# Hybrid encoder block on 8 cores: identity and token gains carried in the first token transfer, steps reordered

## The chip, the cores and the metric

The kernel runs on all 8 cores of one Trainium2 chip. Core c computes 128 of the 1024 token rows (two request groups of 512 tokens). The metric is the time in device microseconds of the slowest core. The engines are TensorE (PE, with its weight loads as PEld), VectorE (DVE), ScalarE (ACT), GpSimd (POOL) and SyncE (SP), which issues every DMA.

## What is computed

```python
def trunk(x, mem, params):
    x = x + mixer_block(x, ...)      # RMSNorm, one input projection, windowed attention and Mamba-2 SSD, merge, output
    x = x + cross_attention(x, mem, ...)
    x = x + swiglu_ffn(x, ...)
    return rms_norm(x, norm_final)

def mixer_block(x, norm_mix, w_in, conv_w, conv_b, attn_sink, a_log, dt_bias, d_skip, ssm_norm, ...):
    u = rms_norm(x, norm_mix)
    q, k, v, z, xbc, dt_raw, gate_raw = jnp.split(u @ w_in, cuts, axis=-1)
    y_attn = windowed_gqa(q, k, v, attn_sink) @ w_br_attn
    y_ssm = ssd_branch(xbc, z, dt_raw, conv_w, conv_b, a_log, dt_bias, d_skip, ssm_norm) @ w_br_ssm
    gates = jax.nn.sigmoid(gate_raw)
    return (gates[..., :D_MODEL] * y_attn + gates[..., D_MODEL:] * y_ssm) @ w_out
```

D_MODEL is 1024, everything is float32, and the SSD branch has 4 groups of 8 heads, a centred convolution of 5 taps and a forward and a backward scan over chunks of 128 tokens. The memory has 256 tokens, the hidden layer of the FFN 2816 columns.

## The kernel before

Every product is made of three fp32r matmuls (lines 366, 369 and 370, helper `product`): a value is split into a high part and the rest, and high by high, high by rest and rest by high are summed in PSUM. Weights come as 100 units of 128 x 2048 floats (1 MB) from one stream. For each unit SP issues the load (`unit` in `sync_program`, L409), ACT writes the high part (`w.high`, L342, about 1.92 us), DVE replaces the unit in its slot by the rest (`w.low`, L348, about 2.29 us), and PE uses it for 2.9 us. There are five ring slots at first and more later; a load waits until PE has finished with the unit that held its slot (semaphore `w_used`), and three high parts are kept.

Nothing is scheduled by a compiler. Each engine has a program, written out by hand as a list of steps after the definitions (`sync_program`, `tensor_program`, `scalar_program`, `gpsimd_program`, `vector_program`), and runs it in that order. Steps of different engines are held together by counting semaphores, so a step that waits holds up everything behind it on its engine.

The work before the first weights: four transfers bring the token rows (`tokens(s)`, L412, 512 KB each, s is a slot of 128 tokens), and two small ones the 128 x 128 identity for transposes (`load_identity`, L445, 64 KB) and the token gains (`load_token_gain`, L451, 128 x 8 floats). ACT squares a slot (L1242), DVE scales it (L1974), PE turns it with the identity (`turn_tokens`, L785), and ACT and DVE split the turned rows (`high_tokens`, L1230, and `rest_tokens`, L1979, both with the gain). Then PE makes the projection for the group g, six tiles of channels (`project(g, i)`), `own_columns` for queries, z and gates.

The SSD branch for group g: ACT reads a tile (`read_tile`), POOL pads it (`pad`, L1853), DVE convolves it (`convolve`, L2065, four instructions), ACT applies silu (L1302), and PE turns it back (`conv_turn`, L724). The decays of all heads are summed once: PE `running_sums`, DVE `own_sums`, PE `turn_sums`, ACT `sum_decays` (L1230 into `expc`), DVE `running_sums` and `store_rows`; SP stores the sums to HBM (`store_sums`, L416) and loads them for each group g, spread over all partitions (`load_sums(g)`, L425, two transfers of 512 KB). Then POOL subtracts (`shift(g)`, L1862), DVE takes the minimum (`log_decay`, L2083), ACT the exponential. Chunks of other tokens are weighted on POOL (`weigh_others(g, a)`, L1891, a is 0 to 2) and multiplied on PE (`states(g, a)`, L680), then come `correlate` (L687) and `offsets` (L694). POOL also makes `weigh_own` (L1882) and `skip` (L1871). `finish_y` (L2118) and `gate_y` (L2125, L2129) on DVE end a group, PE turns it (`turn_y`, L614) and multiplies it by its branch weights (`branch(g, i)`).

Of the kernel before, what the change touches and what calls it, by code (L numbers as in the profile page):

```python
# [25 lines left out]
P = 128  # L26
# [6 lines left out]
D = 1024  # L33
KT = D // P
EPS = 1e-6
BANK = 512
HEADS, KVH, HD = 16, 4, 64
# [161 lines left out]
def open_core(nc, ctx):  # L199
# [46 lines left out]
    m.x_tm, m.sq, m.g_cols = r.take(SLOTS, D), r.take(2, D), r.take(KT)  # L246
# [53 lines left out]
resid_landed y_stored w_hi_ready w_lo_dve w_used part_done proj_read ident_landed g_cols_landed first_landed  # L300
# [81 lines left out]
def sync_program(sp, m, sem, landed, x_landed, dram):  # L382
# [28 lines left out]
    def tokens(s):  # L411
        sp.dma_start(m.x_tm[:, s], dram["x_all"][:, s * D:(s + 1) * D]).then_inc(x_landed[s], 16)  # L412
# [31 lines left out]
    def load_identity():  # L444
        sp.dma_start(m.con[:, 0:P], dram["con"][:, 0:P]).then_inc(sem["ident_landed"], 16)  # L445

    def load_constants():
        sp.dma_start(m.con[:, P:], dram["con"][:, P:]).then_inc(sem["con_landed"], 16)

    def load_token_gain():  # L450
        sp.dma_start(m.g_cols, dram["g_mix"]).then_inc(sem["g_cols_landed"], 16)  # L451
# [22 lines left out]
    load_identity()  # L474
# [3 lines left out]
    load_token_gain()  # L478
    tokens(3)
    unit("x", 0, 0)  # L480
    load_constants()
    load_rows()
    load_step_weights()
    load_taps()
    unit("x", 0, 1)
# [3 lines left out]
    unit("q", 1, 0)  # L489
    unit("bc", 0)  # L490
    unit("z", 0, 0)
    load_reach()
    unit("x", 1, 0)
    unit("z", 0, 1)
# [3 lines left out]
    load_sums(0)  # L498
    unit("z", 1, 0)
    unit("x", 2, 0)  # L500
    unit("z", 1, 1)
    load_sums(1)
    unit("wb", 0, 0)
    unit("wb", 0, 1)
    load_branch_gain()
    unit("bc", 2)
    unit("x", 2, 1)
    unit("z", 2, 0)
    unit("x", 3, 0)
    unit("z", 2, 1)  # L510
    unit("wb", 1, 0)
    load_sums(2)
    unit("wb", 1, 1)
    unit("x", 3, 1)
    unit("bc", 3)
    unit("z", 3, 0)
    unit("z", 3, 1)
    unit("k")
    unit("wb", 2, 0)
    unit("wb", 2, 1)  # L520
    load_sums(3)
    unit("v")
    unit("gate", 0, 0)
    unit("gate", 0, 1)
    unit("gate", 1, 1)
    unit("gate", 1, 0)
    unit("gate", 2, 0)
    unit("gate", 2, 1)
    unit("gate", 3, 0)
    unit("gate", 3, 1)  # L530
    load_memory_gain()
# [4 lines left out]
    unit("mk", 2)  # L536
    unit("mk", 1)
    unit("wa", 0)
    unit("wa", 1)
    unit("mk", 3)  # L540
    load_gain("g_cross", 0)
    unit("wa", 3)
    unit("wa", 2)
    unit("mv", 0)
    unit("wo", 1)
    unit("wo", 0)
    load_resid()
# [36 lines left out]
    unit("down", 5)
    unit("down", 7)
    unit("gu", 8, 0)
    unit("gu", 8, 1)
    unit("gu", 9, 0)
    unit("gu", 9, 1)
    unit("gu", 10, 0)  # L590
    unit("gu", 10, 1)
# [9 lines left out]
def tensor_program(pe, m, sem, w):  # L601
# [395 lines left out]
    project(0, 2)  # L997
    conv_turn(0, 0)
    turn_step_sizes()
# [4 lines left out]
    turn_query(0)  # L1004
    own_columns("q", 1, 1)
    project(0, 4)
    conv_turn(0, 1)
    turn_query(1)
    project(0, 5)
    running_sums()  # L1010
    conv_turn(0, 2)
    own_columns("z", 0, 0)
    conv_turn(0, 3)
    own_columns("z", 0, 1)
    turn_sums()
    conv_turn(0, 4)
    project(1, 0)
    states(0, 0)
    project(1, 1)
# [6 lines left out]
    project(1, 3)  # L1026
    conv_turn(1, 0)
    project(1, 4)
# [10 lines left out]
    project(2, 1)  # L1039
    states(1, 0)  # L1040
    branch(0, 0)
    states(1, 1)
    branch(0, 1)
    states(1, 2)
    correlate(1)
    offsets(1, 0)
    offsets(1, 1)
    project(2, 2)
    conv_turn(2, 0)
# [12 lines left out]
    project(3, 1)  # L1062
    states(2, 0)
    branch(1, 0)
    branch(1, 1)
    states(2, 1)
    states(2, 2)
# [5 lines left out]
    project(3, 3)  # L1073
    project(3, 4)
    conv_turn(3, 1)
# [5 lines left out]
    own_columns("z", 3, 1)  # L1081
    turn_y(2)
    conv_turn(3, 4)
    keys(0)
    keys(1)
    states(3, 0)
    branch(2, 0)
    correlate(3)
    states(3, 1)
    branch(2, 1)  # L1090
    values(0)
    values(1)
# [3 lines left out]
    offsets(3, 0)  # L1096
    offsets(3, 1)
    own_columns("gate", 1, 0)
    diagonal(3)
    own_columns("gate", 1, 1)  # L1100
# [17 lines left out]
    memory_keys(1, 0)  # L1118
    scores(1, 0)
    memory_keys(1, 1)  # L1120
    turn_probs(0, 0)
    turn_probs(0, 1)
    scores(1, 2)
    turn_probs(0, 2)
    scores(1, 4)
    memory_keys(2, 0)
    turn_probs(0, 3)
    memory_keys(2, 1)
    turn_probs(0, 4)
    scores(1, 6)  # L1130
# [95 lines left out]
def scalar_program(act, m, sem, w, x_landed):  # L1226
# [123 lines left out]
    def unit(*name):  # L1350
        w.high(act, U[name])
# [192 lines left out]
    unit("q", 0, 0)  # L1544
    unit("q", 0, 1)
    silu(0, 0)
    copy_step_rows()
    rates()
    read_turned(0, 0)
    read_tile(0, 2)  # L1550
# [3 lines left out]
    unit("q", 1, 1)  # L1554
    unit("bc", 0)
    read_query(0)
    silu(0, 1)
    read_query(1)
    unit("z", 0, 0)
    silu(0, 2)  # L1560
    read_tile(0, 4)
    unit("z", 0, 1)
    read_turned(0, 1)
    read_turned_query(0)
    read_tile(0, 5)
    silu(0, 3)
    unit("x", 1, 0)
    read_turned(0, 2)
    unit("x", 1, 1)
    read_turned(0, 3)  # L1570
    silu(0, 4)
    sum_decays()
    read_turned_query(1)
    unit("bc", 1)
    read_z(0)
    keep_own(0)
    read_turned(0, 4)
    read_tile(1, 0)
    read_states(0, 0)
    silu(0, 5)  # L1580
    read_states(0, 1)
    read_tile(1, 1)
    decay(0)
    read_tile(1, 2)
    unit("z", 1, 0)
    silu(1, 0)
    read_tile(1, 3)
    unit("z", 1, 1)
    silu(1, 1)
# [24 lines left out]
    read_states(1, 1)
    read_tile(2, 1)
    read_tile(2, 2)
    unit("z", 2, 0)
    unit("z", 2, 1)
    read_tile(2, 3)
    silu(2, 1)  # L1620
    read_turned(2, 0)
    read_turned(2, 1)
# [8 lines left out]
    silu(2, 4)  # L1631
    high_y(1)
    read_turned(2, 4)
    y_squares(1)
    read_z(2)
    unit("wb", 1, 1)
    read_tile(3, 0)
    read_tile(3, 1)
    unit("x", 3, 1)
    unit("bc", 3)  # L1640
    silu(2, 5)
    keep_own(2)
    decay(2)
    silu(3, 0)
    unit("z", 3, 0)
    read_states(2, 0)
# [1184 lines left out]
```

## Time and profile before

| what | us |
|---|---|
| median of the runs before | 546.16 (545.29 to 557.62) |
| the profiled execution, its own time | 540.93 |
| its span on the slowest core, core 1 | 539.1 |
| spans of the eight cores | 536.3 to 539.1 |

The profile is of one execution. Times in it count from the first instruction of its core; a line such as L366 is that of the kernel before. PE's granted clock is given as a share of full speed, 2.4 GHz; 0.5 is 1.2 GHz.

### The profile page before, as it was taken

To read this page: it belongs to the slowest core of one execution; us is meant where nothing else is said; L and a number is where in the kernel's file an instruction comes from. 1 tells how busy PE (TensorE), PEld (TensorE's weight loads), DVE (VectorE), ACT (ScalarE), POOL (GpSimd) and SP (SyncE) were. 2 spreads that over 40 slices of the span, in tenths; PEclk is the share of its full clock that TensorE was granted. 3 is DMA by queue.
4 is the path that set the end of the run, shared out by engine and by line. 5 is a ranking of instruction groups with operands and counts; after the bars stand their busy time and mean duration, and the time that the engine had idled before them with its cause. 6 is when DMAs were issued, how large, how long until landed. Compare 5 with 4: busy or idle time off the path is not lost.

```text
span 539.1 us, 6908 instructions; the slowest of 8 cores (536.3 to 539.1 us)
## 1 busy us (share of the span) xinstructions
PE 503.3 (93%) x2673; PEld 420.6 (78%) x2673; DVE 426.9 (79%) x459; ACT 349.0 (65%) x415; POOL 92.2 (17%) x122
## 2 busy tenths in 40 slices
PE   2899999978999799999999899999999989999995
PEld 2888786667778677888977689978889868888784
DVE  1787886899979968999987977367865588988995
ACT  3885684466845538456677767645667688777773
POOL 0112031743453431535100000000000000000000
PEclk9999999989999889999999999999999999999999
DMA  8952934549242746275699961188989899799961
GB/s 202 319 179 102 297 117 117 198 138 308 100 157 78 131 181 235 78 172 219 224 291 324 332 240 74 56 259 268 319 268 278 264 346 334 260 290 342 340 237 40
DMA packets 18672, 117.47 MB, mean 218 GB/s; under 512 B 2192, under 2 KB 2640, under 8 KB 5968
## 3 DMA queue, kind: packets, MB, share of 16 engines
q1 hardware_dynamic: 18640, 117.03, 67.1%
q8 instruction: 21, 0.34, 0.3%
q14 instruction: 11, 0.09, 0.1%
HBM read 116.47 MB, written 0.56 MB: 217 GB/s over the span
## 4 chain that ended last, share of the span: by engine, by line
PE 69%; DVE 12%; DMA 10%; ACT 4%; issue 3%; POOL 1%; SPq 0%; DVEq 0%; ACTq 0%
PE ps L366 20%; PE ps L370 19%; PE ps L369 19%; DVE work L2065 4%; DMA late<-w_all_dram 3%; DVE ring L348 2%; DMA work<-x_all_dram 2%; PE ps L854 2%; DMA late<-mem_dram 2%; DMA work<-sums_dram 2%; ACT w_hi L342 1%; PE ps L680 1%; DMA ring<-w_all_dram 1%; PE ps L839 1%; PE ps L694 1%
## 5 line engine op out<-in xcount | busy, mean ns | idle before, releaser
L348 DVE TENSOR_TENSOR ring<-ring,w_hi 128x2048 fp32r<-128x2048 f32 x69 | 158.2, 2299 | 21.9 <-ACT w_hi L342 21.5
L342 ACT ACTIVATE w_hi<-ring 128x2048 fp32r<-128x2048 f32 x69 | 132.2, 1920 | 42.4 <-PE ps L370 33.0
L366 PE MATMUL ps<-tokens,w_hi 128*128 128x512 f32 (+2 forms) x288 | 104.8, 364 | 5.9 <-DVE ring L348 3.4
L369 PE MATMUL ps<-tokens,w_hi 128*128 128x512 f32 (+2 forms) x288 | 100.3, 348 | 0.0
L370 PE MATMUL ps<-tokens,ring 128*128 128x512 f32 (+2 forms) x272 | 96.0, 353 | 0.0
L1230 ACT ACTIVATE work<-ps 128x512 f32<-128x512 f32 (+3 forms) x88 | 47.3, 553 | 66.9 <-PE ps L370 25.2
L2065 DVE SCALAR_TENSOR_TENSOR work<-work,taps,work 128x512 f32<-128x512 f32 (+1 forms) x96 | 79.0, 824 | 5.5 <-POOL work L1853 2.8
L366 PEld LDWEIGHTS ps<-tokens,w_hi 128*128 128x128 f32 x288 | 56.3, 195 | 15.3 <-issue 8.9
L366 PE MATMUL ps<-w_hi,work 128*128 128x512 f32 x164 | 65.7, 400 | 1.8 <-DVE work L1963 1.8
L370 PE MATMUL ps<-w_hi,work 128*128 128x512 f32 x164 | 64.5, 393 | 0.0
L369 PEld LDWEIGHTS ps<-tokens,w_hi 128*128 128x128 f32 x288 | 56.3, 196 | 7.5 <-issue 1.2
L1853 POOL TENSOR_TENSOR work<-work,con 128x6 f32<-128x6 f32 (+1 forms) x88 | 41.2, 497 | 109.3 <-ACT work L1230 109.3
L370 PEld LDWEIGHTS ps<-tokens,ring 128*128 128x128 f32 x272 | 53.1, 195 | 6.7
L366 PE MATMUL ps<-w_hi,tokens 128*128 128x256 f32 (+1 forms) x168 | 57.9, 344 | 0.0
L370 PE MATMUL ps<-w_hi,tokens 128*128 128x256 f32 (+1 forms) x168 | 56.3, 335 | 0.0
L369 PE MATMUL ps<-ring,tokens 128*128 128x512 f32 (+1 forms) x136 | 47.0, 346 | 0.0
L366 PEld LDWEIGHTS ps<-w_hi,work 128*128 128x128 f32 x164 | 30.8, 188 | 9.1 <-DVE work L1963 2.3
L370 PEld LDWEIGHTS ps<-w_hi,work 128*128 128x128 f32 x164 | 30.8, 188 | 7.0
L348 DVE TENSOR_TENSOR late<-late,w_hi 128x2048 fp32r<-128x2048 f32 x14 | 32.0, 2288 | 4.6 <-ACT w_hi L342 4.6
L370 PEld LDWEIGHTS ps<-w_hi,tokens 128*128 128x128 f32 x168 | 31.6, 188 | 3.6
L366 PEld LDWEIGHTS ps<-w_hi,tokens 128*128 128x128 f32 x168 | 31.7, 189 | 3.4 <-issue 0.5
L342 ACT ACTIVATE w_hi<-late 128x2048 fp32r<-128x2048 f32 x14 | 27.0, 1926 | 9.3 <-PE ps L370 7.5
(208 smaller groups left out, 842.3 us busy)
## 6 DMA issues: line engine op xcount, KB each, us to landing
ring<-w_all_dram SPq DMA_DIRECT2D x69, 1024.0 KB, 8.1
late<-w_all_dram SPq DMA_DIRECT2D x14, 1024.0 KB, 11.4
tokens<-w_all_dram SPq DMA_DIRECT2D x11, 1024.0 KB, 14.4
work<-sums_dram SPq DMA_DIRECT2D x8, 512.0 KB, 7.9
work<-w_all_dram SPq DMA_DIRECT2D x4, 1024.0 KB, 15.0
work<-x_all_dram SPq DMA_DIRECT2D x4, 512.0 KB, 8.8
ring<-w_all_dram SPq DMA_DIRECT2D x2, 512.0 KB, 9.9
late<-g_ssm_dram SPq DMA_DIRECT2D x1, 1024.0 KB, 9.4
```

The lines of the kernel that those rows point to most:

```text
L342: act.activation(m.w_hi[:, u % NR_HI], m.raw[SLOT[u]], ACT.Copy).then_inc(sem["w_hi_ready"], 1)
L348: dve.tensor_tensor(m.w_lo[SLOT[u]], m.raw[SLOT[u]], m.w_hi[:, u % NR_HI].bitcast(F32), ALU.subtract).then_inc(sem["w_lo_dve"], 1)
L366: mm = pe.matmul(out, l_hi, r_hi, start=start, stop=False)
L369: pe.matmul(out, l_hi, r_lo, start=False, stop=False)
L370: return pe.matmul(out, l_lo, r_hi, start=False, stop=stop)
L680: mm = pe.matmul(ps[:, 6 if a else 5], m.b_tm[:, OTHERS[a]], m.xs[:, OTHERS[a]], start=a < 2, stop=a != 1)
L694: pe.matmul(ps[:, 7 - a], m.conv_c, m.states[:, a], start=True, stop=True).then_inc(sem["off_done"], 1)
L839: mm = pe.transpose(ps[:, 6 + n % 2, i * P:(i + 1) * P], m.s_att[:, it, h, kb * P:(kb + 1) * P], ident)
L854: mm = pe.matmul(ps[:, 1, i * HD:(i + 1) * HD], m.pt[:, (3 * i + kb) // 4, c * P:(c + 1) * P], m.v_att[:, kb, g * HD:(g + 1) * HD], start= ...
L1230: act.activation(out, src, func, scale=scale).then_inc(sem[signal], 1)
L1853: pool.tensor_tensor(dst, src, mask, ALU.mult).then_inc(sem["padded"], 1)
L2065: dve.scalar_tensor_tensor(dst, src, m.taps[:, c:c + 1], dst, ALU.mult, ALU.add).then_inc(sem["conv_step"], 1)
```

## The change

The token array in HBM gets 136 more columns in front: the identity (128) and the gains (8). The first token transfer brings rows of 1160 floats (580 KB) and the other three bring 1024 as before; `load_identity` and `load_token_gain` are gone. The gains are used where they land. The identity is copied by a new DVE step, `place_identity`, into the place it had, and PE's first transposes wait for that copy. The file's lists of steps are in another order on all five engines. No other instruction is added or taken away.

```diff
+FRONT = P + KT
...
-    m.x_tm, m.sq, m.g_cols = r.take(SLOTS, D), r.take(2, D), r.take(KT)
+    m.x_front, m.sq = r.take(FRONT + SLOTS * D), r.take(2, D)
+    m.x_tm = m.x_front[:, FRONT:].rearrange("p (s d) -> p s d", s=SLOTS)
+    m.g_cols = m.x_front[:, P:FRONT]
...
     def tokens(s):
-        sp.dma_start(m.x_tm[:, s], dram["x_all"][:, s * D:(s + 1) * D]).then_inc(x_landed[s], 16)
+        c = slice(FRONT + s * D if s else 0, FRONT + (s + 1) * D)
+        sp.dma_start(m.x_front[:, c], dram["x_all"][:, c]).then_inc(x_landed[s], 16)
...
-            pe.wait_ge(sem["ident_landed"], 16)
+            pe.wait_ge(sem["ident_ready"], 1)
...
-        if half == 0 and kt == 0:
-            act.wait_ge(sem["g_cols_landed"], 16)
...
+    def place_identity():
+        dve.wait_ge(x_landed[0], 16)
+        dve.tensor_copy(m.con[:, 0:P], m.x_front[:, 0:P]).then_inc(sem["ident_ready"], 1)
...
     token_mean(0)
     scale_tokens(0)
+    place_identity()
     token_mean(1)
...
@@ tensor_program @@
     conv_turn(0, 0)
-    turn_step_sizes()
...
     own_columns("q", 1, 0)
-    turn_query(0)
     own_columns("q", 1, 1)
...
     project(1, 0)
+    project(1, 1)
     states(0, 0)
-    project(1, 1)
     states(0, 1)
     correlate(0)
...
@@ gpsimd_program @@
     weigh_others(0, 0)
+    skip(0)
     weigh_others(0, 1)
-    weigh_others(0, 2)
     shift(0)
     pad(1, 0)
-    skip(0)
+    weigh_others(0, 2)
+    weigh_own(0)
     pad(1, 1)
-    weigh_own(0)
...
@@ vector_program @@
     gate_y(0)
+    log_decay(1)
     unit("wb", 0, 0)
-    log_decay(1)
     convolve(1, 5)
...
```

SP's queue at its head, before and after. The rows are DMA issues; `work_0_83` is the token area, `con` holds the identity in its first 128 columns, `ring_0_49` is the first weight slot.

```order
L412 DMA work_0_83<-x_all_dram 128x1024
L445 DMA con<-con_dram 128x128
L412 DMA work_0_83<-x_all_dram 128x1024
L388 DMA ring_0_49<-w_all_dram 128x1024
L412 DMA work_0_83<-x_all_dram 128x1024
L451 DMA work_2_85<-g_mix_dram 128x8
L412 DMA work_0_83<-x_all_dram 128x1024
L409 DMA ring_0_49<-w_all_dram 128x1024
```

```order
L416 DMA work_0_83<-x_all_dram 128x1160
L416 DMA work_0_83<-x_all_dram 128x1024
L391 DMA ring_0_49<-w_all_dram 128x1024
L416 DMA work_0_83<-x_all_dram 128x1024
L412 DMA ring_0_49<-w_all_dram 128x1024
L416 DMA work_0_83<-x_all_dram 128x1024
```

The second transfer of tokens stands one issue earlier, the third one as well, and the second half of the first unit has gone ahead of the fourth.

POOL's queue from the first `weigh_others` (L1891 before, L1885 after) to the first `weigh_own` (L1882, now L1876), before and after. L1862, now L1856, is `shift(0)`, the one that waits for the sums to land; L1853, now L1847, is `pad`, four instructions; L1871, now L1865, is `skip(0)`.

```order
L1891 TENSOR_TENSOR work_102<-work_102,win 128x512 x3
L1862 TENSOR_TENSOR work_107<-work_107,sums 128x1024
L1853 TENSOR_TENSOR work_100<-work_100,con 128x3x2
L1853 TENSOR_TENSOR work_100<-work_100,con 128x2
L1853 TENSOR_TENSOR work_100<-work_100,con 128x3x2
L1853 TENSOR_TENSOR work_100<-work_100,con 128x2
L1871 TENSOR_TENSOR y<-work_103,rows 128x512
```

```order
L1885 TENSOR_TENSOR work_101<-work_101,win 128x512
L1865 TENSOR_TENSOR y<-work_102,rows 128x512
L1885 TENSOR_TENSOR work_101<-work_101,win 128x512
L1856 TENSOR_TENSOR work_106<-work_106,sums 128x1024
L1847 TENSOR_TENSOR work_99<-work_99,con 128x3x2
L1847 TENSOR_TENSOR work_99<-work_99,con 128x2
L1847 TENSOR_TENSOR work_99<-work_99,con 128x3x2
L1847 TENSOR_TENSOR work_99<-work_99,con 128x2
L1885 TENSOR_TENSOR work_101<-work_101,win 128x512
```

The third `weigh_others(0, 2)` has moved from ahead of `shift(0)` to behind it and behind `pad(1, 0)`. On PE `states(0, 2)` stands where it did, after `offsets(0, 0)` and ahead of `project(1, 2)`, and waits for it (`xw_ready`).

SP's queue around the second `load_sums`, before and after. L425, now L429, are its two transfers; ring slot 0 is the unit `wb 0 0`, slot 1 is `wb 0 1`, and L384 into `late` is the gain of the branch.

```order
L409 DMA ring_2_51<-w_all_dram 128x2048 [waits w_used]
L409 DMA ring_4_53<-w_all_dram 128x2048 [waits w_used]
L409 DMA ring_3_52<-w_all_dram 128x2048 [waits w_used]
L425 DMA work_24_107<-sums_dram 128x1024 [waits m_ready,sums_stored]
L425 DMA work_24_107<-sums_dram 128x1024
L409 DMA ring_0_49<-w_all_dram 128x2048 [waits w_used]
L409 DMA ring_1_50<-w_all_dram 128x2048 [waits w_used]
L384 DMA late_0_59<-g_ssm_dram 128x2048
```

```order
L412 DMA ring_3_52<-w_all_dram 128x2048 [waits w_used]
L412 DMA ring_2_51<-w_all_dram 128x2048 [waits w_used]
L412 DMA ring_4_53<-w_all_dram 128x2048 [waits w_used]
L412 DMA ring_1_50<-w_all_dram 128x2048 [waits w_used]
L429 DMA work_23_106<-sums_dram 128x1024 [waits m_ready,sums_stored]
L429 DMA work_23_106<-sums_dram 128x1024
L412 DMA ring_0_49<-w_all_dram 128x2048 [waits w_used]
```

The load of `wb 0 1` into slot 1, which waits until PE has finished `project(1, 5)`, now stands ahead of the two sums transfers; the branch gain has gone far ahead, behind `unit x 1 0`.

## Rows read from the trace of the kernel before

**Rows 1.** Page, part 1: busy us of each engine, share of the span.

```profile
PE 503.3 (93%) x2673; PEld 420.6 (78%) x2673; DVE 426.9 (79%) x459; ACT 349.0 (65%) x415; POOL 92.2 (17%) x122
```

**Rows 2.** Waits of PE: who waited for whom, us in total, times, longest.

```profile
PE ps L785 <- DVE work L1974: 9.6, 2, 7.8
PE ps L724 <- ACT work L1302: 4.1, 1, 4.1
PE ps L366 <- DVE ring L348: 3.4, 3, 1.7
```

**Rows 3.** Timeline of SP, start and length in us: the two issues removed.

```profile
1.18 0.41 SPq L445 DMA_DIRECT2D con<-con_dram  x1
...
3.05 1.71 SPq L451 DMA_DIRECT2D work<-g_mix_dram  x1
```

**Rows 4.** Chain that ended last, at the start: start, length, what.

```profile
2.58 11.07 DMA work<-x_all_dram
```

**Rows 5.** DMA issues: KB each, median us from issue to landing.

```profile
con<-con_dram SPq DMA_DIRECT2D x1, 64.0 KB, 4.1
...
work<-g_mix_dram SPq DMA_DIRECT2D x1, 4.0 KB, 10.8
```

**Rows 6.** Timeline of ACT, start, length, in brackets the idle time before.

```profile
5.14 1.06 ACT L1242 ACTIVATE work<-work 128x1024 f32<-128x1024 f32 x1 [2.91 <-DMA work<-x_all_dram]
```

**Rows 7.** Timeline of PE, the transpose of the queries.

```profile
56.71 0.33 PE L793 MATMUL ps<-con,work 128*128 128x128 f32 x1 [0.55 <-ACT work L1230]
```

**Rows 8.** Chain that ended last, the way of the sums to POOL.

```profile
79.44 0.31 ACT expc L1230
...
84.86 9.16 DMA work<-sums_dram
94.09 1.91 POOL work L1862
```

**Rows 9.** Timeline of POOL: weigh_others, and pad(1, 0).

```profile
80.12 3.08 POOL L1891 TENSOR_TENSOR work<-work,win 128x512 f32<-128x512 f32 x3 [7.81 <-DVE win L2038]
...
95.94 1.01 POOL L1853 TENSOR_TENSOR work<-work,con 128x6 f32<-128x6 f32 x4
```

**Rows 10.** Timeline of PE: offsets(0, 0) and conv_turn(1, 0).

```profile
92.62 1.02 PE L694 MATMUL ps<-work,work 128*128 128x512 f32 x2
...
110.61 1.11 PE L724 MATMUL ps<-con,work 128*128 128x128 f32 x4 [4.11 <-ACT work L1302]
```

**Rows 11.** Windows: busy us of PE, PEld, DVE, ACT, POOL; granted clock, DMA share, GB/s.

```profile
100.00:150.00 50.00, 44.15 (x213) 35.59 (x212) 48.01 (x52) 32.49 (x40) 21.79 (x24) 0.97 0.48 162
```

**Rows 12.** DMA issues of 113 to 114 us: load_sums(1).

```profile
work<-sums_dram SPq DMA_DIRECT2D x2, 512.0 KB, 5.8
```

**Rows 13.** DMA issues of 230 to 234 us: load_sums(3), right behind a weight unit.

```profile
work<-sums_dram SPq DMA_DIRECT2D x2, 512.0 KB, 10.3
```

**Rows 14.** Timeline of DVE: log_decay(1).

```profile
135.29 2.18 DVE L2083 SCALAR_TENSOR_TENSOR work<-work,sums 128x128 f32<-128x128 f32 x8
```

**Rows 15.** Timeline of PE: turn_y(1) and project(3, 0).

```profile
183.73 0.44 PE L614 MATMUL ps<-con,work 128*128 128x128 f32 x2 [1.58 <-DVE work L2129]
...
186.02 0.77 PE L366 MATMUL ps<-tokens,w_hi 128*128 128x512 f32 x1 [1.20 <-DVE ring L348]
```

**Rows 16.** Windows after it, columns as in rows 11.

```profile
185.10:191.90 6.80, 5.88 (x14) 4.71 (x15) 5.01 (x9) 2.81 (x5) 3.50 (x1) 0.50 1.01 275
```

**Rows 17.** Timeline of PE on core 4: project(2, 0), attention_branch(0).

```profile
125.23 0.48 PE L366 MATMUL ps<-tokens,w_hi 128*128 128x512 f32 x1 [2.64 <-DVE ring L348]
...
354.11 0.50 PE L366 MATMUL ps<-w_hi,o_hi 128*128 128x512 f32 x1 [0.41 <-DVE o_lo L1963]
```

**Rows 18.** Timeline of PE on core 1: the same two places.

```profile
131.27 0.47 PE L366 MATMUL ps<-tokens,w_hi 128*128 128x512 f32 x1 [1.74 <-DVE ring L348]
...
353.99 0.50 PE L366 MATMUL ps<-w_hi,o_hi 128*128 128x512 f32 x1 [0.42 <-DVE o_lo L1963]
```

**Rows 19.** Windows in the second half, columns as in rows 11.

```profile
400.00:450.00 50.00, 47.17 (x279) 40.66 (x278) 32.76 (x29) 35.43 (x40) 0.00 (x0) 1.00 0.97 304
```

**Rows 20.** Timeline of ACT in the FFN.

```profile
496.43 1.93 ACT L342 ACTIVATE w_hi<-late 128x2048 fp32r<-128x2048 f32 x1 [1.80 <-DMA late<-w_all_dram]
```

More of the change, by code:

```diff
@@ L483, in sync_program @@
     load_step_weights()
+    unit("x", 0, 1)
+    unit("q", 1, 0)
     load_taps()
-    unit("x", 0, 1)
     unit("q", 0, 1)
@@ L1014, in tensor_program @@
     own_columns("z", 0, 1)
+    turn_query(0)
+    conv_turn(0, 4)
     turn_sums()
-    conv_turn(0, 4)
+    turn_query(1)
     project(1, 0)
+    project(1, 1)
     states(0, 0)
-    project(1, 1)
     states(0, 1)
@@ L1039, in tensor_program @@
     project(2, 1)
+    branch(0, 0)
+    branch(0, 1)
     states(1, 0)
-    branch(0, 0)
     states(1, 1)
-    branch(0, 1)
     states(1, 2)
+    offsets(1, 0)
     correlate(1)
-    offsets(1, 0)
     offsets(1, 1)
+    conv_turn(2, 0)
     project(2, 2)
-    conv_turn(2, 0)
     project(2, 3)
@@ L1086, in tensor_program @@
     states(3, 0)
+    states(3, 1)
     branch(2, 0)
     correlate(3)
-    states(3, 1)
     branch(2, 1)
     values(0)
+    offsets(3, 0)
     values(1)
@@ L1095, in tensor_program @@
     own_columns("gate", 0, 1)
-    offsets(3, 0)
     offsets(3, 1)
     own_columns("gate", 1, 0)
+    own_columns("gate", 1, 1)
     diagonal(3)
-    own_columns("gate", 1, 1)
     own_columns("gate", 2, 0)
@@ L1554, in scalar_program @@
     unit("q", 1, 1)
+    read_turned(0, 0)
     unit("bc", 0)
+    silu(0, 1)
     read_query(0)
-    silu(0, 1)
-    read_query(1)
     unit("z", 0, 0)
     silu(0, 2)
+    read_query(1)
+    unit("z", 0, 1)
     read_tile(0, 4)
-    unit("z", 0, 1)
     read_turned(0, 1)
-    read_turned_query(0)
-    read_tile(0, 5)
-    silu(0, 3)
     unit("x", 1, 0)
     read_turned(0, 2)
+    silu(0, 3)
+    read_tile(0, 5)
     unit("x", 1, 1)
@@ L1631, in scalar_program @@
     silu(2, 4)
+    read_turned(2, 4)
+    keep_own(2)
+    unit("wb", 1, 1)
+    read_z(2)
     high_y(1)
-    read_turned(2, 4)
+    read_tile(3, 0)
     y_squares(1)
-    read_z(2)
-    unit("wb", 1, 1)
-    read_tile(3, 0)
     read_tile(3, 1)
+    silu(2, 5)
+    read_states(2, 0)
     unit("x", 3, 1)
+    read_states(2, 1)
+    silu(3, 0)
+    decay(2)
     unit("bc", 3)
[L1641 to L1644, printed above, removed]
     unit("z", 3, 0)
-    read_states(2, 0)
-    read_states(2, 1)
     read_tile(3, 2)
     read_turned(3, 0)
+    silu(3, 1)
     read_tile(3, 3)
-    silu(3, 1)
     silu(3, 2)
@@ L1655, in scalar_program @@
     read_turned(3, 1)
+    silu(3, 3)
     unit("k")
-    silu(3, 3)
     read_turned(3, 2)
+    read_tile(3, 5)
     silu(3, 4)
-    read_tile(3, 5)
     unit("wb", 2, 0)
@@ L1670, in scalar_program @@
     silu(3, 5)
+    unit("gate", 0, 0)
+    y_squares(2)
     read_key(1)
-    keep_own(3)
-    y_squares(2)
-    unit("gate", 0, 0)
     unit("gate", 0, 1)
     decay(3)
+    keep_own(3)
     read_value(0)
+    unit("gate", 1, 0)
+    unit("gate", 1, 1)
+    read_states(3, 1)
     read_value(1)
-    unit("gate", 1, 0)
-    read_states(3, 1)
-    unit("gate", 1, 1)
     unit("gate", 2, 0)
@@ L1684, in scalar_program @@
     read_gate(0)
+    unit("gate", 3, 0)
     read_gate(1)
-    unit("gate", 3, 0)
     y_squares(3)
@@ L1724, in scalar_program @@
     read_probs(1, 3)
+    unit("wa", 2)
     read_probs(1, 4)
@@ L1929, in gpsimd_program @@
     weigh_others(2, 1)
+    weigh_others(2, 2)
     shift(2)
@@ L2518, in vector_program @@
     read_score(7)
+    unit("mk", 2)
     maxima(0, 1)
```

373 lines of the change are left out of this document (182 added, 191 removed).

## The prediction

> **What bounds the kernel now.** I read the page's busy times first. PE is busy 503.3 us of a span of 539.1 [rows 1], so all that an order of steps can give back is the 35.8 us in which PE stands. Then the waits of PE. The greatest, 9.6 us, is for the first two token slots; then come 4.1 us for ACT's silu and 3.4 us for DVE's rest parts of weights [rows 2]. Third, the windows. From 100 to 150 us DVE is busy 48.01 us of 50 and PE 44.15 [rows 11]: there DVE is the bound, and PE's waits are what is left over. Last, the chain of work that ended last, for what feeds DVE there: ACT's exponential of the decays at 79.44, the store and the load of the sums, landed at 84.86 + 9.16 = 94.02, and POOL's `shift(0)` at 94.09 [rows 8]. In the second half the DMA engines are busy 97% [rows 19] and once ACT waits 1.80 us for a weight unit [rows 20], so there the queue of loads is nearly a bound of its own.
>
> **The change part by part.** The sum is made against the profiled execution, 540.93 us, of which 539.1 is the span and 1.8 lies around it. The median of the runs shown is 5.2 us above it (546.16); I add the difference that I find to the median.
>
> (a) The first transfers. Two issues go, of 0.41 and 1.71 us on SP [rows 3]. The first only stood ahead of the second token slot, so that and what follows is issued 0.41 us earlier. The other stood ahead of the fourth slot and lets it and the weights be issued some 2 us earlier, but nothing on the path waits for these. The bytes are the same: the 64 KB of the identity move into the first slot, 512 KB to 580 KB. That one took 5.14 - 0.74 = 4.4 us from issue to use (SP starts at 0.74; ACT's square at 5.14) [rows 6]; 13% more may delay it by up to 0.6 us. The path goes through the third slot, landed at 2.58 + 11.07 = 13.65 [rows 4], with the same bytes ahead of it as before. So the start gives between -0.6 (the removed issue and a little) and +0.6 us (the longer first slot, passed on in full). I take -0.3, nearer to the issue, since the third slot decides. The new DVE copy is an eighth of the token scaling, some 0.2 us; it delays the first transposes, but these wait for the second slot next [rows 2], and that wait hides it. If the second slot came with the first, the copy would cost its 0.2 us.
>
> On this the Trainium skill, page "DMA: Bandwidth & Descriptors", section "Rules for kernel authors", says that many small transfers should be joined, as under 64 KB one mostly pays overhead, and its section on the anatomy of a DMA puts the fixed part at about 2 us. Taken as a cost of each transfer on the path, that would make this part -4 us, a median of 541 to 542. The rows speak against it: the identity landed at 1.18 + 4.1 = 5.3, 0.2 us behind the first slot, and the gains at 3.05 + 10.8 = 13.85, 0.2 us behind the third [rows 4 to 6]. The transfers overlap.
>
> (b) The way of the sums. `turn_query(0)` no longer stands between the queries, where PE waited 0.55 us for ACT [rows 7]. On SP `unit z 0 1` no longer waits behind `unit x 1 0`, and on ACT the silu of tile 4 comes earlier. I lined up ACT's steps with their durations: silu(0, 4) moves from 77.4 to about 76, the exponential from 79.44 [rows 8] to about 78. Then `store_rows` and the landing of the sums are 1 to 1.6 us earlier, and DVE's unbroken stretch of 96 to 131 us with it. I take -1.3, bounds -2 and 0.
>
> (c) A new wait of PE. `weigh_others(0, 2)` takes 3.08 / 3 = 1.03 us [rows 9] and now stands behind `shift(0)` and `pad(1, 0)`. These end 1.91 and 1.01 us after the sums have landed [rows 8, 9]; with (b), at 94.0 - 1.3 + 1.9 + 1.0 + 1.0 = 96.6. PE has done `offsets(0, 0)` by about 92.5 [rows 10] and waits for `states(0, 2)` some 4 us, with `project(1, 2)` and the rest of PE's program behind it. Before, PE waited 4.11 us at `conv_turn(1, 0)` [rows 10], since DVE's convolution was late. That later wait now goes: `project(1, 4)` stands ahead of the turn, and PE arrives 4 us later. DVE, the bound here, has the same steps between `shift(0)` and `unit x 2 0`. So the new wait takes the place of the old: 0 us. If DVE should wait for a tile of PE's delayed `project(1, 2)`, up to 2 us are lost.
>
> (d) The second load of the sums. `unit wb 0 1` now stands ahead of it and waits for `project(1, 5)`, which ends at about 120 us instead of the issue at 113 before. Landing took 5.8 us alone [rows 12], and 10.3 where a weight unit is just ahead [rows 13]; so the sums land at 130 to 131 and `shift(1)` ends 2 us later, 132.5. `log_decay(1)`, 2.18 us, started at 135.29 [rows 14], but DVE now wants it ahead of `unit wb 0 0`, at about 132. DVE waits 0.5 to 2 us. What is behind it is the rest parts for `branch(0, ...)`, the last tile and so `correlate(1)`. I take +0.8 on the path.
>
> (e) PE at 184 us. It waited 1.58 us and 1.20 us for DVE [rows 15] and was then granted half the clock for 6.8 us [rows 16], 1.2 instead of 2.4 GHz: 3.4 us lost. In the new order PE spends its waits earlier (it comes to `turn_y(1)` about 1 us later relative to DVE), so less is waited there. I take half of the clock's price, -1.7, bounds -3.4 (the low stretch is gone) and +3.4 (another low stretch, from (c) or (d), comes on top of the present ones).
>
> (f) The second half. SP's order of the loads is new, and some units come up to 2 us later than ACT took them before (`gu 2 1`, `gu 3 0`), by counting places in a queue that delivers one unit in 3.1 us. A unit has about 1.3 us of slack between ACT and PE. I take +0.5, bounds 0 and 3. All other moves in this half (ACT's reads, DVE's rest parts by one place) stand beside PE's work, of which 48 us in 50 are busy; without that cover each would cost at most one of DVE's 2.3 us.
>
> Sum: -0.3 - 1.3 + 0 + 0.8 - 1.7 + 0.5 = -2.0 us, so 538.9 us for a profiled execution and 544.2 as a median.
>
> **The rivals.** Absorbed: the gain of the first part is lost again before the end. Core 4 began `project(2, 0)` 6.04 us ahead of core 1 (125.23 against 131.27) and was 0.12 us behind it at the attention branch (354.11 against 353.99) [rows 17, 18]. An early core meets the waits and low clocks of the middle that a late one doesn't. Against it: the change can move every core. Time: 546, as before.
>
> Slower: the new wait of (c). It is a wait of 4 us on every core in a stretch that had PE unbroken up to 106 us. If PE is granted the low clock after it for as long as in [rows 16], 6.8 us, that is 3.4 us lost on `project(1, 2)` and `project(1, 3)`; tiles reach DVE late, DVE idles, and with (d) in full (+2) and the present losses at 184 us kept, the sum is -0.3 - 1.3 + 3.4 + 2 + 0.5 = +4.3, a median of 550.5. It decides from the point where DVE waits for `read_tile(1, 2)`, that is where PE ends `project(1, 2)` after about 104.5 us. For it speaks that PE took the low clock after its wait of 4.11 us too (0.97 as a mean of the window) [rows 11]; against it, that this old low stretch goes with the old wait.
>
> The Trainium skill, page "TensorE: Matmul & The Clock Gate", part on the HAM clock gate, has the clock follow how busy the PE has been recently. By that the wait of (c) has its low stretch for certain, and the rival's 550.5 hangs on whether DVE can cover it; the rows agree in so far as each low stretch here follows waits of PE.
>
> The low clocks go: if in (e) both waits shrink to nothing, the term is -3.4 and the start gives all of its -0.6; with (b) at -1.6 and (f) at 0 the sum is about -5 and the median 541.
>
> The change does what it says in (a) but nothing else counts: then 546 too, and it is held within the first rival.
>
> **How the numbers follow.** I give my forecast 0.45, the absorbed gain 0.2, the slower one 0.2, the gone low clocks 0.15. The predicted time is that of the forecast, 544.2. The range reaches to both outer cases and a little past them, for the bounds of (a) to (f): 539.5 to 551. A measurement of this kernel tells about 2% (11 us) from no change: 535.2 and 557.1. No case reaches these; beyond them I leave 0.05 for several low stretches less and 0.04 for more of them, or loads of the second half late by their bounds.
>
> **What would show it.** In the profile of the changed kernel: the third token slot's square on ACT at 13.2 to 13.6; `shift(0)` on POOL at 92 to 93.2; PE waiting 3 to 5 us for POOL's `weigh_others` near 93 us and not at `conv_turn(1, 0)`; POOL or DVE waiting for the sums near 131; waits before `project(3, 0)` of less than 1.5 us in all; PE waiting at most 1 us for late weights in the FFN. The prediction is wrong if `shift(0)` is not earlier, if DVE has gaps between 96 and 130 us, or if the second half loses more than 2 us to loads.

## The result and the profile after

The changed kernel takes 548.22 us as a median of 18 runs, the kernel before 544.78 us as a median of 18 (the three runs shown ahead of the prediction had 546.16). The ratio is 1.0059, with an interval of 1.0044 to 1.0075: 3 us slower. I had forecast 2 us faster. The time lies in my range (539.5 to 551.0), but the sign was wrong.

The cores tell more than the slowest of them. Spans and granted clocks of the profiled execution, whose own time is 545.54 us:

```profile
core 0: 530.9 us, clock 0.991
core 1: 543.8 us, clock 0.984
core 2: 532.0 us, clock 0.987
core 3: 542.1 us, clock 0.980
core 4: 538.2 us, clock 0.991
core 5: 542.7 us, clock 0.982
core 6: 538.0 us, clock 0.983
core 7: 542.6 us, clock 0.988
```

Before, they lay between 536.3 and 539.1. Core 0 is now 6 us earlier than before and core 1 is 5 us later. So each kernel below has three numbers: the ratio of its time to the kernel before, the mean span of its cores, and their standard deviation. In many runs one or more pairs of cores had a mean clock under 0.97: means and deviations leave such pairs out, a ratio compares runs without them, and where none could be compared the table says "none", or "not usable" where those compared had such pairs too. The ± is the error of the mean, from drawing whole runs anew; the error of a deviation, found likewise, is at most 0.2 us for before, changed, e1, e7 and e8, and 0.5 for e3. The "e" numbers are the experiments below.

| kernel | ratio (95%) | cores | mean span, us | deviation, us |
|---|---|---|---|---|
| before | 1 | 342 | 538.7 ± 0.1 | 2.4 |
| changed | 1.0059 (1.0044 to 1.0075) | 136 | 539.4 ± 0.3 | 4.9 |
| e1 changed, late order as before | 1.006 (0.9989 to 1.0132) | 80 | 537.1 ± 0.4 | 4.2 |
| e2 before, late order new | 1.0069 (1.0033 to 1.0105) | 58 | 541.5 ± 0.4 | 3.4 |
| e3 changed, POOL as before | none | 26 | 539.3 ± 1.0 | 5.5 |
| e4, e11, e15 before, first transfer widened | 1.0257 (1.0199 to 1.0315), not usable | 56 | 538.0 ± 0.3 | 3.0 |
| e5 before, late loads new, SP alone | 1.0079 (1.0027 to 1.0131) | 46 | 541.9 ± 0.1 | 2.9 |
| e6 before, late order new but SP's | 1.0012 (0.9986 to 1.0037) | 84 | 539.0 ± 0.2 | 2.2 |
| e7 changed, second sums as before | 1.0045 (1.0007 to 1.0083) | 74 | 539.2 ± 0.3 | 3.7 |
| e8 changed, e1 and e7 together | 1.000 (0.9983 to 1.0017) | 82 | 538.0 ± 0.2 | 2.6 |
| e9 before, loads of the cross attention new | 1.0068 (1.0011 to 1.0126), not usable | 34 | 540.2 ± 0.5 | 3.4 |
| e10 before, loads of the FFN new | none | 20 | 539.6 ± 0.3 | 2.7 |
| e12, e16 as e8, POOL as before | none | 44 | 537.8 ± 0.4 | 3.0 |
| e13 before, unit wq 2 late | none | 8 | 540.0 | 3.1 |
| e14 changed, unit wq 2 early | 0.9774 (0.9598 to 0.9951), not usable | 36 | 537.6 ± 0.5 | 4.7 |

The deviation counts because the time is that of the slowest of eight cores. Where all eight cores counted, the slowest span was 542.1 us as a mean of 19 runs before and 546.0 of 16 after, 3.9 apart; the means of the cores are only 0.7 apart. The rest, 3.2, is spread.

The busy times on core 1, against [rows 1]:

```profile
PE 506.9 (93%) x2673; PEld 421.3 (77%) x2673; DVE 424.7 (78%) x460; ACT 348.5 (64%) x415; POOL 93.4 (17%) x122
```

PE stands 36.9 us where it stood 35.8. Its waits, against [rows 2] (whom it waited for, us in total, times, longest):

```profile
PE ps L781 <- DVE con L1962: 10.4, 1, 10.4
PE ps L676 <- POOL work L1885: 3.4, 1, 3.4
PE ps L369 <- DVE ring L351: 3.3, 4, 2.0
...
PE ps L977 <- DVE work L2322: 1.9, 2, 1.3
```

The first is the identity's copy at the start, in place of the scaling of the tokens. The second is the new wait for `weigh_others(0, 2)`; the 4.1 us for silu are gone. The last is new: `turn_hidden` in the FFN, where PE had waited 0.2 us before.

The way of the sums, in the chain that ended last on core 1 (start, length, what), against [rows 8]:

```profile
83.78 8.65 DMA work<-sums_dram
92.50 1.89 POOL work L1856
94.39 0.96 POOL work L1847 x4
95.36 1.12 POOL work L1885
96.52 1.89 PE ps L676 x2
```

`shift(0)` starts at 92.50 instead of 94.09, and behind it stand `pad(1, 0)`, `weigh_others(0, 2)` and PE, as the prediction had it. The chain didn't lead from POOL to PE here before. PE's timeline at that place, first core 1, then core 0:

```profile
96.52 1.89 PE L676 MATMUL ps<-work,work 128*128 128x512 f32 x2 [3.36 <-POOL work L1885]
...
91.52 1.12 PE L676 MATMUL ps<-work,work 128*128 128x512 f32 x2 [0.47 <-POOL work L1885]
```

On core 0 POOL waited 1.56 us for the sums, on core 1 4.21 (timeline of POOL, cores 0 and 1):

```profile
87.50 1.90 POOL L1856 TENSOR_TENSOR work<-work,sums 128x1024 f32<-128x1024 f32 x1 [1.56 <-DMA work<-sums_dram]
...
92.50 1.89 POOL L1856 TENSOR_TENSOR work<-work,sums 128x1024 f32<-128x1024 f32 x1 [4.21 <-DMA work<-sums_dram]
```

The second sums do it again. DVE's `log_decay(1)` on cores 0, 1 and 4, against [rows 14]:

```profile
126.71 2.18 DVE L2081 SCALAR_TENSOR_TENSOR work<-work,sums 128x128 f32<-128x128 f32 x8
...
133.22 2.96 DVE L2081 SCALAR_TENSOR_TENSOR work<-work,sums 128x128 f32<-128x128 f32 x8 [1.98 <-POOL work L1856]
...
133.22 2.95 DVE L2081 SCALAR_TENSOR_TENSOR work<-work,sums 128x128 f32<-128x128 f32 x8 [4.07 <-POOL work L1856]
```

Cores 0, 2 and 6 don't wait there, the other five 2.0 to 4.1 us. The two transfers of `load_sums(1)` took 6.1 to 10.7 us from issue to landing, by core, where they had taken 4.7 to 6.3 before. PE on core 4 then waits 3.75 us at `project(2, 1)`:

```profile
137.62 0.50 PE L369 MATMUL ps<-tokens,w_hi 128*128 128x512 f32 x1 [3.75 <-ACT zs L1226]
```

In the second half ACT waits for loads that before came in time (timeline of ACT on core 1: units gu 2 1, down 3 and gu 6 0). Before, its waits for loads there were 1.25, 1.80 [rows 20] and 0.83 us, all after 485 us:

```profile
451.82 1.92 ACT L345 ACTIVATE w_hi<-tokens 128x2048 fp32r<-128x2048 f32 x1 [2.07 <-DMA tokens<-w_all_dram]
...
480.63 1.92 ACT L345 ACTIVATE w_hi<-ring 128x2048 fp32r<-128x2048 f32 x1 [1.26 <-DMA ring<-w_all_dram]
484.23 1.92 ACT L345 ACTIVATE w_hi<-tokens 128x2048 fp32r<-128x2048 f32 x1 [1.68 <-DMA tokens<-w_all_dram]
```

### The profile page after: what moved, and what is told of

The parts are those of the page before. It is cut to its first block, busy times and chain, and to the rows that moved or that the text cites. A ratio compares the mean times of both kernels' runs of the same rounds, so it can differ in the third digit from the quotient of the medians.

```text
span 543.8 us, 6908 instructions; the slowest of 8 cores (530.9 to 543.8 us)
## 1 busy us (share of the span) xinstructions
PE 506.9 (93%) x2673; PEld 421.3 (77%) x2673; DVE 424.7 (78%) x460; ACT 348.5 (64%) x415; POOL 93.4 (17%) x122
## 4 chain that ended last, share of the span: by engine, by line
PE 62%; DMA 17%; DVE 7%; issue 6%; ACT 6%; POOL 1%; SPq 1%; ACTq 0%; DVEq 0%; POOLq 0%
PE ps L369 18%; PE ps L373 17%; PE ps L372 17%; DMA tokens<-w_all_dram 6%; DMA ring<-w_all_dram 5%; ACT w_hi L345 3%; DMA late<-mem_dram 2%; DMA late<-w_all_dram 2%; PE ps L850 2%; DMA work<-sums_dram 2%; DVE ring L351 1%; ACT work L1226 1%; PE ps L676 1%; PE ps L690 1%; PE ps L835 1%
## 5 line engine op out<-in xcount | busy, mean ns | idle before, releaser
L351 DVE TENSOR_TENSOR ring<-ring,w_hi 128x2048 fp32r<-128x2048 f32 x69 | 160.5, 2332 | 26.5 <-ACT w_hi L345 26.1
L2063 DVE SCALAR_TENSOR_TENSOR work<-work,taps,work 128x512 f32<-128x512 f32 (+1 forms) x96 | 74.5, 777 | 4.6 <-POOL work L1847 1.9
L1847 POOL TENSOR_TENSOR work<-work,con 128x6 f32<-128x6 f32 (+1 forms) x88 | 39.0, 472 | 107.0 <-ACT work L1226 107.0
```

Of the source, the lines that this page charges most:

```text
L351: dve.tensor_tensor(m.w_lo[SLOT[u]], m.raw[SLOT[u]], m.w_hi[:, u % NR_HI].bitcast(F32), ALU.subtract).then_inc(sem["w_lo_dve"], 1)
L1847: pool.tensor_tensor(dst, src, mask, ALU.mult).then_inc(sem["padded"], 1)
L2063: dve.scalar_tensor_tensor(dst, src, m.taps[:, c:c + 1], dst, ALU.mult, ALU.add).then_inc(sem["conv_step"], 1)
```

## The experiments

The prediction's sum had one small term for the second half, from the attention branch on. The two profiles raised two theories: the late loads cost more (theory 1), or the cores' spread made in the first half sets the time (theory 2).

### The late order: e1, e2, e5, e6

e1 takes the changed kernel and gives SP, PE, ACT and DVE their old order from the attention branch on; e2 takes the kernel before and gives them the new one. SP's part of e2 and the whole edit of e5 (the first lines; the FFN's follow in the same way):

```diff
     unit("wo", 3)
-    unit("wq", 0)
     unit("mv", 1)
+    unit("wq", 0)
     unit("wq", 1)
-    unit("wq", 2)
     unit("wq", 3)
+    unit("mv", 2)
     unit("mv", 3)
+    unit("wq", 2)
...
```

> The changed kernel, with the order of the kernel before from the attention branch on (SP from the load of the residual on, ACT from the split of the attended rows, DVE from the first value unit of the memory). Theory 1, the order of the loads in the second half costs it: PE's steps from the attention branch to the end take about 176 us on every core as before (they took 178 us as a mean over the cores in the changed kernel, 181 on core 5), no wait in the FFN, and the time falls by 2 to 4 us against the changed kernel, to 544 to 546 where the kernel before has 544.8. Theory 2, the spread between the cores that the first half makes (slowest 4.9 us behind the mean) sets the time and the late half is innocent: it stays at 547 to 549, with cores apart by 8 us or more at the end.

> The kernel before, with the changed order only from the attention branch on. Theory 1: slower than before by 2 to 3 us (547 to 548), with waits of PE in the FFN at the transposes of hidden tiles 1 and 5 on most cores. Theory 2: the cores arrive together, so no core is short of loads: within 0.7 us of the kernel before.

e2 settles theory 1: the late order alone makes the kernel before 0.69% slower and its cores 2.8 us later. e1 takes it off again: 2.3 us less as a mean, 1.6 us ahead of before. But its time isn't seen to fall below before (1.006, an interval that takes in 1), for its cores are 4.2 us apart. Both theories hold a part. The profiles say the same stage by stage. From PE's start at `attention_branch(0)` (the place of [rows 17, 18]) to the end of the span the eight cores take 185.0 us as a mean before, 187.1 in the changed kernel and 185.0 in e1. e5 and e6 split the late order between SP and the rest.

> The kernel before, in which only SP's order of the loads from the load of the residual on is that of the changed kernel; PE, ACT, DVE and POOL keep theirs. Theory 1a, the late loads cost it (wq 2, gu 2 1 and gu 6 0 land 12 to 17 us later in SP's new queue): as much slower as the whole late order, a ratio to before of 1.005 to 1.008, with waits of PE at the third product of the cross queries and in the FFN. Theory 1b, the order of the steps on ACT and DVE costs it: within 0.2% of before.

> The complement: the kernel before with the changed order from the attention branch on of PE, ACT and DVE, and SP's old order. Theory 1a: within 0.2% of before, no wait of PE over 0.3 us at the third product of the cross queries. Theory 1b: 0.4 to 0.7% slower.

SP's order is nearly all of it: 1.0079 against 1.0012, 3.2 us against 0.3 as means, and 188.1 against 185.7 us from the attention branch to the end. The timelines of ACT and PE on core 0 of e5 show how it goes at the unit wq 2:

```profile
393.79 1.92 ACT L342 ACTIVATE w_hi<-late 128x2048 fp32r<-128x2048 f32 x1 [3.12 <-DMA late<-w_all_dram]
...
398.68 0.50 PE L366 MATMUL ps<-w_hi,work 128*128 128x512 f32 x1 [1.21 <-DVE work L1963]
```

Behind that unit ACT has the split of the second turned half, so PE waits for DVE's rest of it. Before, ACT waited 0.90 us there, for PE. Near 440 us, after two waits of 1.4 and 0.8 us ahead of the FFN that were there before, PE is granted 1.2 GHz for 3.4 us on cores 0, 4, 5 and 6, which costs 1.7 us each; in the profile of before no core had that. Windows of core 0 of e5, then of core 4 of e6 (columns as in [rows 11]):

```profile
440.50:443.90 3.40, 3.40 (x9) 2.63 (x10) 2.67 (x3) 2.25 (x3) 0.00 (x0) 0.50 0.96 311
...
437.50:440.90 3.40, 3.02 (x7) 2.44 (x8) 3.12 (x3) 3.37 (x4) 0.00 (x0) 0.50 1.02 330
```

That the late unit's wait makes this low stretch is not shown. e6 has the old loads and no such wait, and two of its cores have the stretch; cores 1, 2 and 7 of e5 waited 1.61, 1.85 and 1.18 us and haven't. In the profiles of before, changed, e1, e2, e5 to e9 and e14 a low stretch at this place came on 14 of the 30 cores whose PE had waited over 0.6 us at the third product of the cross queries, and on 6 of the other 50. So the wait may make it likelier.

### Which of the late loads: e9, e10, e13, e14

e9 has the new order of SP up to the unit gu 0 0 only, e10 from down 1 on only.

> The kernel before, with SP's new order only from the load of the residual to the unit gu 0 0 (the cross attention's loads: wq 2 behind mv 2 and mv 3, mv 1 ahead of wq 0). Theory 1c, the late unit wq 2 and the low clock that follows PE's wait for it cost most: PE waits 0.5 to 1.8 us at the third product of the cross queries, four or five cores in eight have a low clock near 439 us, the cores are 2 us later as a mean, ratio 1.004 to 1.006. Rival 1d, the order of the FFN's loads costs it: ratio 1.000 to 1.002 here.

> The kernel before, with SP's new order only from the unit down 1 on (gu 2 1, gu 3 0, gu 6 0 late). Theory 1c: PE waits about 0.6 us for them as a mean, ratio 1.001 to 1.003. Rival 1d: 1.005 to 1.008, with no wait at the cross queries.

1.5 ± 0.5 and 0.9 ± 0.3 us as means of the cores; together 2.4, by few cores, where e5 has 3.2. Neither part is the whole: the expectation's 1c and 1d are both half right. e9's PE waited 0.67 to 2.37 us at the third product of the cross queries, on all cores. Then one unit alone, in (e13) and out (e14):

```diff
     unit("wq", 1)
-    unit("wq", 2)
     unit("wq", 3)
     unit("mv", 3)
+    unit("wq", 2)
```

> The kernel before with one line moved in SP's program: the unit wq 2 behind mv 3 instead of behind wq 1. Theory 1e, this one unit is the cost of the cross part: it lands 6 to 10 us later, PE waits 0.5 to 1.5 us at the third product of the cross queries, about half of the cores have a low clock near 439 us, and the cores' mean is 1 to 2 us above before. Rival 1f: the slack covers it and the other moves of e9 (mv 1, gu 0 1, the gain) are needed too: mean within 0.5 us, no wait.

> The changed kernel with the unit wq 2 moved back behind wq 1, nothing else. Theory 1e: no wait of PE at the third product of the cross queries, the cores' mean 1 to 2 us below the changed kernel's 539.4, ratio to before 1.002 to 1.004. Rival 1f: as the changed kernel, 1.006, with PE waiting there or at the next product.

e14's PE has no wait over 0.3 us at that product, so the wait is the late unit's. What it costs is less clear. e14's cores are 1.8 ± 0.6 us ahead of the changed kernel's, but the kernel before, measured beside e14, had 537.1 us there, by only six cores, so e14 may be as far behind it as the changed kernel is. By the profiles the removal saves 0.5 us: the 240 matmuls of PE around the cross queries take 44.3 us as before, on six cores of e14, against 44.8 in the changed kernel. The loss in the FFN stays. So theory 1e is not shown. e13 is inconclusive: eight cores, and in its profile only one core waits over 0.2 us. Its mv 2 is still behind, so the unit had less ahead of it than in e9.

### The spread: e3, e7, e8

e3 puts `weigh_others(0, 2)` ahead of `shift(0)` again in the changed kernel; e7 undoes the moves around the second sums.

```diff
@@ gpsimd_program, e3 @@
     weigh_others(0, 0)
-    skip(0)
     weigh_others(0, 1)
+    weigh_others(0, 2)
     shift(0)
     pad(1, 0)
-    weigh_others(0, 2)
-    weigh_own(0)
+    skip(0)
     pad(1, 1)
+    weigh_own(0)
```

```diff
@@ sync_program, e7 @@
-    unit("wb", 0, 1)
     load_sums(1)
+    unit("wb", 0, 1)
     unit("wb", 0, 0)
@@ vector_program, e7 @@
-    log_decay(1)
     unit("wb", 0, 0)
+    log_decay(1)
```

> The changed kernel, with POOL's steps up to pad(1, 1) in the order of the kernel before, weigh_others(0, 2) ahead of shift(0). Theory 2a, the wait of PE at states(0, 2), which differs from core to core with the landing of the sums (0.0 to 3.4 us and more), makes the cores drift apart: PE has no wait there, the cores are within 3 us of each other at the attention branch, and the time falls by 2 us or more. Rival: the wait only goes back to conv_turn(1, 0) or to DVE's parts, the cores drift as before and the time is within 1 us of the changed kernel's 548.

PE's wait at `states(0, 2)` went to `conv_turn(1, 0)`, 2.5 to 4.0 us, and the cores are as far apart as in the changed kernel (5.5 against 4.9). Theory 2a falls; the rival is right as to waits and spread, and its time is not told.

> The changed kernel with two swaps undone: SP issues load_sums(1) ahead of the unit wb 0 1, and DVE does log_decay(1) behind the unit wb 0 0. Theory 3, DVE's wait for the second sums (0.0 to 4.1 us, different on each core) drives the cores apart: PE's wait at project(2, 1) falls from 1.1 us as a mean to under 0.3, the cores' spans have a standard deviation of 3 us instead of 4.9, and the time falls by 1 to 2.5 us against the changed kernel. Rival: the differences come from the landing of the first sums and from the start, and the clock; deviation and time as in the changed kernel.

> Both: the late order of the kernel before and the two swaps of the second sums undone, in the changed kernel. Theories 1 and 3 together: the gain of the first half (1.4 us as a mean of the cores) is kept and the cores stay together, so the time is 1 to 2 us below the kernel before. If theory 3 is wrong: as with the late order alone, 0.2 to 0.4% above before.

In e7 `load_sums(1)` is issued at 108 to 113 us on the eight cores instead of 115 to 121, and DVE doesn't wait for it on any core. Core 0 of e7:

```profile
131.31 2.29 DVE L351 TENSOR_TENSOR ring<-ring,w_hi 128x2048 fp32r<-128x2048 f32 x1
133.51 2.19 DVE L2081 SCALAR_TENSOR_TENSOR work<-work,sums 128x128 f32<-128x128 f32 x8
```

All cores now wait the same 1.3 us, at `project(2, 0)`. The deviation falls from 4.9 to 3.7 us, and from 4.2 to 2.6 with the old late order (e1 to e8). The mean doesn't fall. The slowest span does, where all eight cores counted: 544.4 in e7 against 546.0 in the changed kernel, 541.4 in e8 against 544.8 in e1, over 6, 16, 6 and 4 runs. The ratios alone would not show it, for their intervals overlap. e8 comes out at the kernel before, 1.000, not below it as I expected: its mean is 0.7 us ahead, its deviation 0.2 above. That is no version that beats both.

The place can be read in the profiles. The start of one and the same matmul of PE lies this far apart between the first and the last core, before and after the wait at `project(2, 1)`, that is near 132 and near 161 us:

| kernel | near 132 us | near 161 us |
|---|---|---|
| before | 4.5 | 4.5 |
| changed | 6.0 | 9.5 |
| e1 | 3.3 | 8.1 |
| e7 | 5.7 | 5.7 |
| e8 | 5.1 | 5.1 |

So the second sums' wait opens 3.5 to 4.8 us there, and with the two swaps undone nothing opens. The late loads add to it: in the changed kernel the distance goes from 10.3 us near 308 us to 12.8 near 498, in the kernel before it stays at 2.8. With both undone (e8) the deviation is that of before within its error, 2.6 against 2.4.

### The steps (a) and (c): e4, e11, e15, e12, e16

e4, e11 and e15 are one kernel, the kernel before with the first transfer widened, the identity copied and the small transfers gone. e12 and e16 are e8 with e3's POOL.

> The kernel before with the first transfer widened, the identity copied by DVE, and nothing else moved (SP's head without the two small transfers). My prediction for this part: -0.3 us (bounds -0.6 and +0.6), 544.5. Rival, by the trace of the changed kernel: the first slot lands later on half of the cores (PE's first transpose at 10.1 to 10.4 us instead of 7.2 to 8.2) and the delay of 0.5 us as a mean at the step sizes is passed on: 545.3, up to 1 us slower.

> The same kernel as in e4, since few of its runs had all cores at full clock: the first transfer widened, nothing else moved. My prediction: -0.3 us (-0.6 to +0.6), ratio 0.999 to 1.001. Rival: the late first slot on half of the cores is passed on, ratio 1.001 to 1.002.

> The kernel of e4 and e11 again, for a time with all cores at full clock: my prediction 0.999 to 1.001; rival 1.001 to 1.002.

> The kernel of e8 (changed kernel with the late order and the second sums as before), and POOL's steps up to pad(1, 1) in the order of before: weigh_others(0, 2) ahead of shift(0). By my step (c), 0 us: PE's wait of 3 to 4 us goes from states(0, 2) to conv_turn(1, 0), and the ratio to before stays within 0.2% of e8's 1.000. Rival, the new wait of PE costs: 0.3 to 0.6% faster than e8. Rival, POOL's order has a gain of its own (shift(0) about 1 us later here behind the third weigh_others): 0.2% slower or more, with DVE's log_decay(0) later.

> The kernel of e12 again, for the same reason. Step (c), 0 us: ratio within 0.2% of e8's 1.000. Rivals: 0.3 to 0.6% faster (the new wait costs), or 0.2% and more slower (POOL's order has a gain of its own).

The cores give 538.0 ± 0.3 for the first, against 538.7. But e4, e11 and e15 were measured on three chips, and against the kernel before on the same one they are 0.2, -1.1 and 0.6 us off, each ± 0.5: no loss of 1 us shows, and the sign stays open. The second gives 537.8 ± 0.4 against e8's 538.0: no cost of PE's new wait shows, as (c) said. Whether 0.2% lies in either stays open.

## Why the prediction was wrong

The step that failed is (f), "I take +0.5, bounds 0 and 3". The late loads measured +3.2 us as a mean of the cores (e5), and e2, with all engines' late steps, +2.8. The mechanism was named, the size was wrong. I counted places in the queue for gu 2 1 and gu 3 0 and left out two units with more to lose: wq 2, moved behind mv 3, for which ACT waited 3.1 us on core 0 of e5; and gu 6 0, which before landed at 466.8 us and was taken by ACT at 478.4, and now landed at 484.2 with ACT waiting for it. I also priced only waits and left the clock out, though I had used it in (e): a low stretch near 440 us cost half of e5's cores 1.7 us. The upper bound of the term was about right. In the changed kernel itself the late order cost less, 2.3 us by the means (539.4 against e1's 537.1) and 2.1 by the profiles (187.1 against 185.0). With the first part's -1.6 (below) that is the +0.7 by which the mean of the cores rose.

The second fault is not a term but what I summed. I followed core 1 and took its sum for the kernel's. (d) read "DVE waits 0.5 to 2 us"; by the cores it was 0, 0, 0, 2.0, 2.5, 2.7, 3.2 and 4.1. Such a wait costs the mean little, and the slowest of eight much: of the 3.9 us between the slowest spans, 3.2 are spread, some of it made by the late loads too. Nothing in the sum or the range stood for it.

The other steps, on core 1 unless said:

- (a) -0.3, bounds -0.6 and 0.6: within about 1 us of nothing (e4, e11, e15). The first slot's square came at 7.66 instead of 5.14 [rows 6], far outside my 0.6 us, and the third slot's at 11.70 instead of 13.67, where I had said 13.2 to 13.6. PE's step sizes came 0.9 us later there (32.35 against 31.40) and no later as a mean over the profiles, 30.5 us on 88 cores with the change and on 56 without. The rule of the Trainium skill ("DMA: Bandwidth & Descriptors", "Rules for kernel authors"), taken as -4 us, doesn't show here. The 2 us for each transfer, of which I made the 4, stand in that page's section on the anatomy of a DMA for transfers that GpSimd issues; here SP issues them. With -4 in place of -0.3 the sum would be -5.7 and the median 540.5, not 541 to 542.
- (b) -1.3: `shift(0)` 1.6 us earlier on core 1, 0.9 as a mean of the eight. Right.
- (c) 0: the new wait was 3.4 us (4 forecast), the old one went, and e12 and e16 show no price. Right on the mean. The low stretch that the slower rival feared did come, right behind this wait, for 3.4 us on six of eight cores at 93 to 97 us; cores 0 and 2, with waits of 0.47 and 1.31 us, had none. It took the place of the one that six cores had before near 108 us, behind `conv_turn(1, 0)`. One of my signs of being wrong came true as well: DVE stood 1.44 us for ACT at 121.5, where it had no gap before.
- (d) The times were right: issue at 120.6 (120), DVE's start at 133.2 (about 132 and a wait). The place was too: PE's next wait is at `project(2, 1)`. Its effect on the spread I missed.
- (e) -1.7: the low stretch near 185 us was 3.4 us instead of 6.8 on core 1, so 1.7 came back. But not by my reason, for the waits ahead of it were 0.46 and 2.05 us, not under 1.5 in all. That was luck. And core 1 lost 3.4 us in a new low stretch near 302 us (below).
- First part in all, (a) to (e): -2.5 forecast, -1.6 ± 0.4 by e1, about right as a mean. PE reached the attention branch 1.6 us earlier as a mean of the eight cores' profiles (351.7 against 353.3), but 1.5 us later on core 1 (355.5 against 354.0), by that low stretch.

PE's timeline at the two waits and the windows of the low stretches on core 1 (near 185 us, against [rows 16], and one near 302 us that cores 1 and 3 had been spared before):

```profile
181.76 0.66 PE L610 MATMUL ps<-con,work 128*128 128x128 f32 x4 [0.46 <-DVE work L2127]
...
184.90 0.47 PE L369 MATMUL ps<-tokens,w_hi 128*128 128x512 f32 x1 [2.05 <-DVE ring L351]
```

```profile
185.50:188.90 3.40, 3.40 (x10) 2.64 (x9) 3.40 (x3) 1.28 (x3) 3.36 (x2) 0.50 1.01 422
301.60:308.40 6.80, 6.80 (x27) 6.03 (x28) 4.80 (x9) 5.27 (x5) 0.00 (x0) 0.50 0.64 236
```

The rivals: "slower" came true in sign but by another mechanism; no cost of its wait shows (e12, e16). "Absorbed" had the right question and the wrong answer: I took from core 4 that early cores are caught up with. In the changed kernel core 0 is 9.5 us ahead of core 1 at the attention branch and stays ahead. Why the cores are drawn together in one order and not in the other is not settled. e7 and e8 show that the second sums' wait opens the distance, and the two profiles show one place where it closed: before, the stretch at half the clock near 300 us spared cores 1 and 3, core 1 the last of the eight, and the distance fell from 5.6 to 2.8 us; in the changed kernel it spared core 2 alone, an early one, and the distance stayed, 9.5 and then 10.3.

## What to carry to other kernels

On a chip of eight cores, price a moved wait for a DMA by its spread over the cores, not by one core: read the place on all of them first, for the metric is the slowest. Where the loads are nearly a bound, go through a new order of the queue unit by unit, slack against new landing, including those far behind the first that gets late. Price the clock as well as the waits: a low stretch of 3.4 us costs 1.7, and here it came on some cores and not on others with the same waits.

## What the runs showed that I had not expected

POOL's `weigh_others`, 128 x 512, took 1.04 us at 79.77 and 3.09 at 85.21 on the same core; DVE's `log_decay` took 2.18 or 2.96 us. Rows of POOL on core 1:

```profile
79.77 1.04 POOL L1885 TENSOR_TENSOR work<-work,win 128x512 f32<-128x512 f32 x1 [7.00 <-DVE win L2036]
...
85.21 3.09 POOL L1885 TENSOR_TENSOR work<-work,win 128x512 f32<-128x512 f32 x1
```

With the widened slot PE's first transpose starts after 9 us on 44 of 88 cores in eleven profiles, with the starts in two groups near 7.5 and 10 us; with the old one on 17 of 56 in seven. No run shows the reason.
